# Block product operands formed from x without the norm, the norm's factors applied to gate and up

### Which function is being tuned?

```python
def rmsnorm(x, g):
    return x * lax.rsqrt(mean(x * x, -1, keepdims=True) + EPS) * g

def swiglu(h, w_gate, w_up, w_down):
    return (silu(h @ w_gate) * (h @ w_up)) @ w_down

x = x + 0.5 * swiglu(rmsnorm(x, g_ffn1), w1_gate, w1_up, w1_down)
...
x = x + merged @ w_out
x = x + 0.5 * swiglu(rmsnorm(x, g_ffn2), w2_gate, w2_up, w2_down)
```

### What does the change do?

- Slab 1 goes from the fp32 pairs to the block products: three pairs are left, the order of blocks begins with slab 1, and down pass 0 follows the first two products of slab 2, as in later rounds.
- The token operands are formed from x times gain alone, without `rstd`; those of P1, P5 and P6 for each chunk as it comes. ScalarE writes `Bt` directly, and GpSimd has no part in the operands.
- The squares of a chunk are added once on VectorE (eight slices to four); TensorE sums the four slices per token into one column (`token_sums`), so root and reciprocal act on 128x3 values; TensorE spreads them over the partitions (`spread_factors`), and ScalarE copies them to `factors`.
- In each slab VectorE multiplies by the factors: gate 0 and gate 1 before Silu, up 1 in its bank, and Silu's result of gate 0 once more in place of up 0: eight operations more for each slab.
- DMA: the weights of slab 0 come in quarters and those of slab 1 behind x, in `raw`.

```diff
+
+BLOCKS = [("up", 1, p) for p in range(7)]
+for it_ in range(FFN_ITERS - 1):
     f_ = 2 * it_ + 2
     BLOCKS += [("up", f_, p) for p in (P1, P5)] + [("down", it_, b) for b in range(4)]
     BLOCKS += [("up", f_, p) for p in (P6, P2, P7, P3, P4)] + [("up", f_ + 1, p) for p in range(7)]
...
-            for j in range(2):
-                for i in range(4):
-                    if j == 0:
-                        sp_.dma_start(x[:, 0, 2 * i:2 * i + 2], xT[0, :, 2 * i:2 * i + 2]).then_inc(x_first[i], 16)
-                    by_half = lambda w: w.rearrange("p (a k) -> p a k", a=2)[:, :, 2 * P * i:2 * P * (i + 1)]
-                    sp_.dma_start(by_half(w_first[j][:]), by_half(ffn1[j])).then_inc(first_in[4 * j + i], 16)
-            sp_.dma_start(x[:, 1], xT[1]).then_inc(x_in[1], 16)
-            sp_.dma_start(x[:, 2], xT[2]).then_inc(x_in[2], 16)
-            down_slab(0)
+            for i in range(4):
+                quarter = slice(4 * P * i, 4 * P * (i + 1))
+                sp_.dma_start(x[:, 0, 2 * i:2 * i + 2], xT[0, :, 2 * i:2 * i + 2]).then_inc(x_first[i], 16)
+                sp_.dma_start(w_first[:, quarter], ffn1[0, :, quarter]).then_inc(first_in[i], 16)
+            for c in range(1, NC):
+                for i in range(2):
+                    ks = slice(KT // 2 * i, KT // 2 * (i + 1))
...
+                pe.matmul(out, ones, ssum[:, m % 2], start=True, stop=True).then_inc(sum_full, 1)
+
+            def token_sums(c):
+
+                if c > 0:
+                    pe.wait_ge(std_ready, c)
+                pe.wait_ge(halves_added, c + 1)
+                for j, o in enumerate(TOKENS_AT):
+                    for i in range(KT // 2):
+                        mm = pe.matmul(ps[:, 7, j:j + 1], sq8[:, c % 2, i, o:o + P], ones[:, 0:1], start=(i == 0), stop=(i == KT // 2 - 1))
                 mm.then_inc(sum_full, 1)
+
+            def spread_factors(c):
+
+                pe.wait_ge(rstd_ready, c + 1)
+                if c > 0:
+                    pe.wait_ge(factors_out, c)
+                for j, o in enumerate(TOKENS_AT):
+                    mm = pe.matmul(ps[:, 6, o:o + P], token_rstd[:, c, j:j + 1].to_broadcast([P, P]), ident, start=True, stop=True)
+                mm.then_inc(factors_full, 1)
 
...
-                    if j == 0:
-                        pe.wait_ge(xg_ready, 8 * c + k + 1)
-                    if q < 2 and k % 2 == 0:
-                        pe.wait_ge(first_in[4 * q + k // 2], 16)
-                    if k == sum_at and sum_of is not None:
-                        norm_sum(sum_of)
+                    pe.wait_ge(xg_ready, 8 * c + k + 1)
+                    if c == 0 and k % 2 == 0:
+                        pe.wait_ge(first_in[k // 2], 16)
+                    if k in meanwhile:
+                        what, m = meanwhile[k]
+                        what(m)
                     for half, full in ((0, gate_full), (1, up_full)):
-                        o = half * KT * P + k * P
...
@@ -1290,17 +1307,14 @@
             for _ in range(WARM):
                 pe.matmul(bank(6, 2 * P), ones, con[:, 0:2 * P], start=True, stop=True)
 
-            pair(0)
-            pair(1, 0)
-            pair(2, 1)
-            pair(3, 2)
-            pair(4)
-            pair(5)
-            down(0, 0, 24)
-            for f in (2, 3):
-                for p in range(7):
-                    product(f, p)
-            for it in range(1, LAST_IT):
+            pair(0, {})
+            pair(1, {1: (token_sums, 0), 4: (spread_factors, 0)})
+            pair(2, {0: (token_sums, 1), 4: (spread_factors, 1), 7: (token_sums, 2)})
+            product(1, P1)
...
+            def token_root(c):
+
+                act.wait_ge(sum_full, c + 1)
+                act.activation(token_rstd[:, c], ps[:, 7, 0:3], ACT.Sqrt, bias=eps, scale=1.0 / D).then_inc(std_ready, 1)
+
+            def factors_in(c):
+
+                act.wait_ge(factors_full, c + 1)
+                for h in range(2):
+                    ins = act.activation(factors[h][:, :, cols_of(c)], ps[:, 6, 2 * QW * h:2 * QW * (h + 1)].rearrange("p (i t) -> p i t", i=2),
+                                         ACT.Copy)
+                ins.then_inc(factors_out, 1)
+
+            def scaled(m, k0=0, k1=KT):
+
+                for k in range(k0, k1):
+                    act.wait_ge(x_first[k // 2] if m == 0 else x_in[m][k // 4], 16)
+                    act.activation(Bt[:, k // 4, :, k % 4, cols_of(m)], x[:, m, k, :].rearrange("p (i t) -> p i t", i=QUARTERS), ACT.Copy,
+                                   scale=con[:, C_G + k:C_G + k + 1]).then_inc(xg_ready, 1)
...
+            def first_high(c):
+
+                act.wait_ge(xg_ready, 8 * c + 4)
+                for h in range(2):
+                    act.activation(t_at(P1, h)[0][:, :, cols_of(c)], Bt[:, 0, 2 * h, :, cols_of(c)], ACT.Copy).then_inc(first_split, 1)
...
+            scaled(0, 0, 4)
+            first_high(0)
+            total_high(P5, 0)
+            scaled(0, 4, 8)
             squares_of_half(0, 0)
             squares_of_half(0, 1)
+            total_high(P6, 0)
             scaled(1)
+            token_root(0)
             squares_of_half(1, 0)
             squares_of_half(1, 1)
-            root(0)
-            pair(0)
-            scaled(2)
+            first_high(1)
+            total_high(P5, 1)
+            scaled(2, 0, 4)
+            factors_in(0)
+            total_high(P6, 1)
+            scaled(2, 4, 8)
+            block_high(0)
             squares_of_half(2, 0)
             squares_of_half(2, 1)
-            pair(1)
-            root(1)
-            for n in range(RING_SLOTS):
-                block_high(n)
-            pair(2)
-            root(2)
-            pair(3)
-            t_high(P1, 0)
-            t_high(P1, 1)
-            pair(4)
-            t_high(P5, 0)
-            t_high(P5, 1)
-            pair(5)
-            for p in (P7, P6, P2):
-                t_high(p, 0)
-                t_high(p, 1)
+            token_root(1)
+            first_high(2)
+            total_high(P5, 2)
+            total_high(P6, 2)
+            block_high(1)
+            block_high(2)
+            factors_in(1)
+            block_high(3)
+            token_root(2)
+            pair_silu(0)
+            t_high(P2, 0)
+            pair_high(0)
+            t_high(P2, 1)
+            pair_silu(1)
+            block_high(4)
+            pair_high(1)
+            factors_in(2)
+            t_high(P7, 0)
+            t_high(P7, 1)
+            pair_silu(2)
+            t_high(P3, 0)
+            pair_high(2)
+            t_high(P3, 1)
+            meanwhile = {("up", 1, P5): (P4,)}
...
+            def add_half(m):
+                dve.wait_ge(halves_squared, 2 * (m + 1))
+                n = KT // 2
+                tt(sq8[:, m % 2, 0:n], sq8[:, m % 2, 0:n], sq8[:, m % 2, n:2 * n], ALU.add).then_inc(halves_added, 1)
+
+            def token_invert(c):
+
+                dve.wait_ge(std_ready, c + 1)
+                dve.reciprocal(token_rstd[:, c], token_rstd[:, c]).then_inc(rstd_ready, 1)
+
+            def total(p, c):
+
+                if p == P5:
+                    dve.wait_ge(xg_ready, 8 * c + 4)
+                    tt(t_total(P5, c), quadrant(0, 1, c), quadrant(0, 0, c), ALU.subtract).then_inc(t_summed, 1)
+                elif p == P6:
+                    dve.wait_ge(xg_ready, 8 * c + 8)
+                    dve.wait_ge(t_summed, SUMMED[P5, c])
+                    tt(t_total(P6, c), quadrant(1, 1, c), t_total(P5, c), ALU.subtract).then_inc(t_summed, 1)
...
-            def factored(c):
-
-                for k in range(2):
-                    by_quarter = lambda a: a.rearrange("p k (i t) -> p k i t", i=QUARTERS)
-                    tt(Bt[:, k, :, :, QW * c:QW * (c + 1)].rearrange("p i k t -> p k i t"), by_quarter(xg[:, c, 4 * k:4 * k + 4, :]),
-                       rstd[:, c, :].rearrange("p (i t) -> p i t", i=QUARTERS).unsqueeze(1).to_broadcast([P, 4, QUARTERS, QW]),
-                       ALU.mult).then_inc(bt_done, 1)
...
+            def pair_scale(c):
+
+                dve.wait_ge(gate_full, c + 1)
+                dve.wait_ge(up_full, c + 1)
+                dve.wait_ge(factors_out, c + 1)
+                for h in range(2):
+                    both = ps[:, gate_bank(c):gate_bank(c) + 2, 2 * QW * h:2 * QW * (h + 1)].rearrange("p b (i t) -> p b i t", i=2)
+                    last = tt(both, both, factors[h][:, :, cols_of(c)].unsqueeze(1).to_broadcast([P, 2, 2, QW]), ALU.mult)
+                last.then_inc(gates_scaled, 1)
...
             def gate_zero(f, h):
                 dve.wait_ge(*prod_at(f, P2, h))
-                if f > 2:
+                tt(bank_c(f, h), bank_c(f, h), aS[:, h], ALU.add).then_inc(in_bank, 1)
+
+            def scale_gate_zero(f, h):
+                dve.wait_ge(in_bank, 6 * (f - 1) + h + 1)
+                if f > 1:
                     dve.wait_ge(*mul_at(f - 1, h, 0))
```

(156 more changed lines are left out.)

272 lines of the change are left out of this document (107 added, 165 removed).

### What does the profiler show before the change?

The page is one execution under the profiler, slowest core; times in us unless marked ns, Lnnn a source line. Parts: engine busy times, 40 slices in busy tenths (PEclk is TensorE's granted clock), DMA queues, the critical chain, the costliest instruction groups (busy, mean ns, idle before and its releaser), DMA issues.

```text
span 1187.4 us, 20990 instructions; the slowest of 8 cores (1181.4 to 1187.4 us)
## 1 busy us (share of the span) xinstructions
PE 1158.9 (98%) x8657; PEld 1109.6 (93%) x8657; DVE 530.4 (45%) x1091; ACT 352.1 (30%) x745; POOL 431.0 (36%) x323
## 2 busy tenths in 40 slices
PE   8799899999999999999999999999999999999997
PEld 5469899999999999999999999999988998799997
DVE  0679544444545444544444447930654222532211
ACT  4543323232232314131313236414123421320011
POOL 0236746455554545454546458621131000000000
PEclk9899999999999999999999999999999999999999
DMA  9010111101120110101212112222026883278864
GB/s 263 27 36 1 71 37 54 55 37 71 36 72 36 63 45 37 72 36 36 72 36 72 37 57 88 76 67 72 1 72 202 269 273 111 102 265 284 285 237 170
DMA packets 22109, 116.81 MB, mean 98 GB/s; under 512 B 2648, under 2 KB 7128, under 8 KB 9216
## 3 DMA queue, kind: packets, MB, share of 16 engines
q1 hardware_dynamic: 22016, 115.49, 29.2%
HBM read 112.03 MB, written 1.73 MB: 96 GB/s over the span
## 4 chain that ended last, share of the span: by engine, by line
PE 86%; DVE 6%; ACT 3%; DMA 3%; SPq 1%; issue 1%; DVEq 0%; ACTq 0%
PE ps L887 20%; PE ps L889 19%; PE ps L888 19%; PE ps L1122 16%; PE ps L1056 2%; PE ps L1058 2%; PE ps L1057 2%; DMA x<-xT 1%; DVE t_lo L1812 1%; DMA raw<-mixw 1%; PE ps L1161 1%; DVE Bt L1806 1%; DMA own_w<-ownw 1%; DVE rstd L1775 1%; ACT xg L1457 1%
## 5 line engine op out<-in xcount | busy, mean ns | idle before, releaser
L887 PE MATMUL ps<-t_hi,r_hi 128*128 128x258 f32 x1120 | 317.3, 283 | 3.0 <-DVE aS L1900 3.0
L888 PE MATMUL ps<-t_lo,r_hi 128*128 128x258 f32 x1120 | 316.8, 283 | 0.0
L889 PE MATMUL ps<-t_hi,r_lo 128*128 128x258 f32 x1120 | 316.5, 283 | 0.0
L825 POOL TENSOR_TENSOR r_lo<-raw,r_hi 128x512 fp32r<-128x512 f32 x124 | 164.2, 1325 | 234.3 <-ACT r_hi L1495 234.3
L887 PEld LDWEIGHTS ps<-t_hi,r_hi 128*128 128x128 f32 x1120 | 212.6, 190 | 3.2 <-issue 3.2
L888 PEld LDWEIGHTS ps<-t_lo,r_hi 128*128 128x128 f32 x1120 | 212.6, 190 | 0.0
L889 PEld LDWEIGHTS ps<-t_hi,r_lo 128*128 128x128 f32 x1120 | 212.2, 189 | 0.0
L1883 DVE SCALAR_TENSOR_TENSOR x<-ps,x 128x344 f32<-128x344 f32 x264 | 134.7, 515 | 138.3 <-PE ps L889 138.3
L887 PE MATMUL ps<-act_hi,r_hi 128*128 128x344 f32 x528 | 170.5, 323 | 4.4 <-DVE x L1883 4.1
L889 PE MATMUL ps<-act_hi,r_lo 128*128 128x344 f32 x528 | 170.2, 322 | 0.0
L888 PE MATMUL ps<-act_lo,r_hi 128*128 128x344 f32 x528 | 169.1, 320 | 0.0
(11 more groups left out here) (318 smaller groups left out, 1790.4 us busy)
## 6 DMA issues: line engine op xcount, KB each, us to landing
own_w<-ownw SPq DMA_DIRECT2D x55, 1024.0 KB, 6.2
raw<-ffn SPq DMA_DIRECT2D x31, 1024.0 KB, 5.8
raw<-mixw SPq DMA_DIRECT2D x9, 1024.0 KB, 6.3
x<-xT SPq DMA_DIRECT2D x2, 1376.0 KB, 14.7
w_first<-ffn SPq DMA_DIRECT2D x8, 256.0 KB, 9.3
x<-xT SPq DMA_DIRECT2D x4, 344.0 KB, 8.3
kc<-kc_in SPq DMA_DIRECT2D x1, 1152.0 KB, 13.3
vc<-vc_in SPq DMA_DIRECT2D x1, 1152.0 KB, 17.9
```

The lines of the kernel that those rows point to most:

```text
L825: pool.tensor_tensor(flat_block(r_lo, n), source_of(n), flat_block(r_hi, n).bitcast(F32), ALU.subtract).then_inc(blk_ready, 1)
L887: pe.matmul(out, w_hi, x_hi, start=start, stop=False)
L888: pe.matmul(out, w_hi, x_lo, start=False, stop=False)
L889: return pe.matmul(out, w_lo, x_hi, start=False, stop=stop)
```

### How fast was the old version?

| | us |
|---|---|
| median of 3 runs | 1192.32 (1191.61 to 1195.41) |
| profiled execution | 1189.22 |
| its span, slowest core | 1187.4 |
| PE busy | 1158.9 (98%) |
| DVE busy | 530.4 (45%) |
| ACT busy | 352.1 (30%) |
| POOL busy | 431.0 (36%) |

### What was expected?

The prediction took TensorE to bound the kernel, with other engines setting the pace only near the start. A gain of about 18 us there, less no cost to about 3 us for the factors, gave 1174 us, range 1166 to 1185 us.

### What happened to the run time?

The kernel now needs 1.4% more time.

| | us |
|---|---|
| before, median of 4 runs | 1192.11 (1191.61 to 1195.41) |
| changed, median of 4 runs | 1212.88 (1201.06 to 1221.21) |
| ratio | 1.0135, 95% interval 1.0092 to 1.0177 |
| span of the profiled execution, slowest core | 1216.6 (before 1187.4) |

The changed kernel is 1.35% slower by this ratio, and 1.7% by the medians.

What follows compares the result with a forecast made beforehand.

Steps and rivals of the forecast that it cites:

- TensorE bounds the kernel, the others set the pace near the start: TensorE is busy all 70 us of 130:200; VectorE, ScalarE and GpSimd set the pace only near the start.
- The point from which both kernels have the same work left comes 18 us earlier: At the start: equal point at 90 us in the kernel before, near 72 us after the change; gain about 18 us.
- TensorE's own work falls by 8 us: At the start: 28.4 us of fp32 pairs go, about 20 us of slab 1's half products come; about 8 us less.
- three wide norm sums against many small ones, "even": At the start: the three wide norm sums, 5.4 us, become many small ones, taken as even in cost.
- The first products wait for ScalarE's queue; slab 1 ends near 72 us: At the start: ScalarE does some 9 us for each of three chunks, then pairs, splits and a copy, in one queue.
- somewhat over 20: Slab 1: seven half products, 168 matmuls, take about 20 us, somewhat over that with the gaps.
- The factors end ahead of the product that needs them and cost 0 to 3 us: Steady part: eight more VectorE operations of about 0.43 us per slab, some 70 us in all, cost nothing to about 3 us.
- TensorE waits for all of the 3.4 us in each slab, 1244 us: Rival, every slab: factors lengthen the chain at product edges, 70 us lost against 18 saved, about 1244 us; slower had 0.06.

### Why was the prediction wrong?

The prediction was 1174 us, 18 us less than the kernel before; measured were 1212.88 us against 1192.11 us. The main cause of the loss is TensorE's granted clock. In both kernels it mostly falls to 0.81 of full speed at 13 us and stays there for 160 us, but the change has filled TensorE's gaps in that stretch, so that the changed kernel pays for the fall in full: 13.3 us on a core's span, against 4.6 us in the kernel before. And the change makes a pause of 1.0 to 1.8 us behind the last slab, after which some pair of cores falls again in 6 of the 13 executions that had no other disturbance. On cores whose clock never fell the two kernels take the same: 1184.9 us changed, 1184.1 us before (medians). With the one fall they take 1198.2 and 1188.7 us, so that the change costs 9.5 us. With the second one the changed kernel's cores take 1216.5 us, another 18 us. The chip's time is that of its slowest core.

The clock explains the loss, but not why nothing is gained without a fall. There the forecast of 18 us less, with 0 to 3 us for the factors, missed by some 14 us at the start of the kernel and by 2 us or more on the factors.

- **TensorE bounds the kernel, the others set the pace near the start.** Right. In the changed kernel TensorE was busy 119.3 us of the first 130, before 110.3.
- **The point from which both kernels have the same work left comes 18 us earlier, with no term for the clock.** The step that failed. It took times from stretches at nearly full clock and applied them to one that has it only by chance. Without a fall the first addition into x of the second down pass stands at 153.9 and 154.1 us, against 157.7 to 161.7 us (median 158.4) in the profile of the kernel before: about 4 us gained, not 18. With the fall, it stands at 166.4 us on a core of the same execution. Why does the kernel before not pay so much? There the same fall moved that addition from 159.5 to 161.5 us only, measured with some work added on VectorE that did not change the time (1192.55 us). Its TensorE had 17.2 us of idle time in the first 130 us, 7.0 us of it waiting for the root and 6.4 us for VectorE, and with the fall 7.0 us in all: the slower clock used up 10.2 us of waits. In the changed kernel it had 12.3 us, and 9.6 us with the fall. The change took the waits away and with them the cushion.
- **TensorE's own work falls by 8 us; three wide norm sums against many small ones, "even".** Wrong in a term, and this is the largest part of the missing gain that a run shows. The 72 records of one-column matmuls took 9.9 us in the fallen state and 8.2 us at full clock, against 5.4 us for the wide ones. In the fallen state the clock went down to 0.5 behind each group, for some 3.5 us behind the first two, though TensorE had no gap there; on a core at full clock it did so behind two of the three. With a quarter of these matmuls each group took 0.85 us in place of 3.2 us, the clock did not go to 0.5 behind them, only after the wait ahead of slab 1's first product, and that product began at 48.9 us in place of 58.9 us. Cores with one fall ended 9.2 us earlier, the only two without a fall 6.6 us. The Trainium skill, "TensorE: Matmul & The Clock Gate", Part 1, says that a hardware monitor sets the clock by how busy the array has been and that the cold state is 1.2 GHz. The trace agrees in the level, 0.50 of 2.4 GHz. The stretch ahead of it counts as busy in the profile, with one column to compute in each matmul. A smaller slip is in the sum: the 168 matmuls of slab 1 at 130 ns are 21.8 us, not 20.
- **The first products wait for ScalarE's queue; slab 1 ends near 72 us.** Slab 1 ended at 81.1 us without a fall and at 87.1 us with one. The wait for ScalarE is there, but it is 2.3 us, for the first copy of a product; another of 2.0 to 3.2 us, for VectorE's low part of the pairs' result, stands ahead of the first product. That product began at 52.5 us on the core without a fall, and until 58 us the granted clock was 0.50. So slab 1 took 28.6 us there, not somewhat over 20. The 9 us between 72 and 81.1 us are the larger part of the 14 us missing at the start.
- **The factors end ahead of the product that needs them and cost 0 to 3 us.** They did not always end ahead: TensorE waited some 0.2 us in a round and 1.0 to 1.8 us behind the last slab. A round of two slabs and a down pass went from 63.04 to 63.48 us, the last one from 59.1 to 60.6 us. Without the factors in slabs 2 to 21, cores with one fall took 1193.2 us in place of 1198.2 us, so they cost 5.0 us. I had priced all eight at 0.43 us. Two have both operands in SBUF and take 0.95 and 1.03 us in the mean, up to 1.5 us while GpSimd works in SBUF; the same engine's multiplications from PSUM take 0.42 us at that time. The Trainium skill, "SBUF — State Buffer", "SBUF: two separate sides", says that VectorE and GpSimd lock one pair of ports against each other, for VectorE with two SBUF inputs when the GpSimd operation reads SBUF; the trace agrees, 0.94 and 1.51 us beside GpSimd's operations.
- **"TensorE waits for all of the 3.4 us in each slab, 1244 us."** Not so; for the last operand of a slab's result it waited 3.5 us in ten waits over the whole span. What neither the forecast nor this rival had is that one wait has a price beyond its length. The pause behind the last slab grew from 0.2 us to 1.0 to 1.8 us. With the factors left out of that slab alone it was 0.2 us, none of 6 executions had a second fall, and the time was 1203.1 us; with the factors left out of all slabs between the second and the last, and the pause kept (1.3 to 1.7 us), 3 of 6 had one, and the time was 1215.4 us. The changed kernel itself had it in 3 of 10 on the same chip, with three more in which a longer disturbance could hide it.

What sets the first fall stays open. It came at 13 us, after 9 us of matmuls on all cores, on 49 of 76 core pairs of the kernel before on one chip, on 68 of 68 on another, on 27 of 52 on a third, and on none in its first profile. The changed kernel had it more often: on 14 of 16 core pairs on the first of these chips and on 35 of 40 on the third. So the chip and the moment have a part in it, and the changed start seems to have one, too; which of its pieces is not shown. Moving VectorE's and ScalarE's work on chunk 0 behind it changed nothing (14 of 16 core pairs). Nor is it shown why only some core pairs fall after the same pause. The Trainium skill, "TensorE: Matmul & The Clock Gate", Part 1, tells of a peak-current limiter that takes a die to 13/16 of the clock when three of its cores run dense matmuls, and holds it while the load lasts. The level agrees with the 0.81 here. The rest differs: the falls came by pairs of cores and not by dies, and the clock was back at 1.00 after 160 us under the same load. The measurement decides here.

### What carries over to other kernels?

Read the granted clock of a stretch before pricing it, and price it at the level of a run that fell, too: filling TensorE's waits brings little where the waits were the cushion of a slower clock. Then look at each place where all cores pause together ahead of full work; in this kernel, operations that lengthened such a pause by 1 us cost 18 us in about half of the executions. A few wide matmuls may cost less than many with one column, and a VectorE operation of two operands beside a busy GpSimd should have one of them in PSUM.

### What did the runs show of the hardware?

- The granted clock has a level of 0.81 between 1.2 and 2.4 GHz. It came on pairs of cores (0 and 1, 2 and 3, ...) at nearly the same time, and held for 160 us: 13 to 173 us, 740.5 to 901 us. Under it a round of products and down pass took 70.2 us, against 63.5 us.
- One-column fp32 matmuls ran at 3.2 us for 24 records (2.7 us at full clock). Behind them the clock went to 0.5 for some 3.5 us, without a gap in TensorE's work; behind groups of 6 records it did not.
- 1.3 to 1.7 us of pause, then full work on all cores: in 3 of 6 executions a pair of cores fell to 0.81, some 5 us later in the profiled one. 0.2 us of pause: none of 6.
- 258-column multiplications of VectorE: 0.42 us with an operand in PSUM; with both in SBUF 0.43 us in the median of 160, and 0.94 to 1.51 us beside GpSimd's operations.
